# A decoder layer on eight cores: the first unit swapped, phase-change loads moved, output weights issued later

## The diff under test

The first head begins with its retention unit of block 0; its G chain runs during that unit and the merge of the two follows one unit later. Scores move to bank 5, and the chunks rotate through banks 0 to 3. The first head's R weights are loaded after tile 9, its G weights after tile 18 together with the third matrix. At the first phase change the first tiles, a gain row and the key block are loaded into places of memory that are free by then, ahead of the barrier, and TensorE and VectorE wait for the barrier only after their first tiles. The output weights `w_xo` (matrix 12) are issued after the five first tiles. At the second phase change the first feed-forward inputs are loaded when the last attention block begins, and the first residual tiles after half of the first up projection.

```diff
-        us += [(h, "G", 0), (h, "R", 0), (h, "G", 4), (h, "G", 1), (h, "R", 1)]
+        us += [(h, "R", 0), (h, "G", 0)] if h == 0 else [(h, "G", 0), (h, "R", 0)]
+        us += [(h, "G", 4), (h, "G", 1), (h, "R", 1)]
...
-        b = n % 3
-        if n >= 3:
-            pe.wait_ge(*drained(CHUNKS[n - 3]))
+        b = n % 4
+        if n >= 4:
+            pe.wait_ge(*drained(CHUNKS[n - 4]))
...
-            if last is not None:
-                pe.wait_ge(*d_AT(last))
+            free(5)
             for i in range(4):
-                mm = pe.matmul(out=bank(3)...
+                mm = pe.matmul(out=bank(5)...
...
             if hf:
-                free(5)
+                pe.wait_ge(*d_AT(u))
...
# GpSimd, opening
-            if n in (3, 10, 18):
-                load_w(pool, (3, 10, 18).index(n))
-        midcum(pool, 0)
+            if n == 9:
+                load_w(pool, 1)
+            if n == 18:
+                load_w(pool, 0)
+                load_w(pool, 2)
...
# GpSimd, end of the mixer
-        load_w(pool, 12)
+        for hf in range(2):
+            pool.wait_ge(*st_kv[hf]("MK", 1))
+        load_kv(pool, 0)
...
# SyncE, with the core of the last unit
+                sp.wait_ge(*st_m[0]((3, "R", 0)))
+                load_m(sp, MORD[0])
+                load_m(sp, MORD[1])
+                sp.dma_start(out=t2.gpost["g_post_mix"][:], ...)
+                sp.dma_start(out=t2.xs[:], in_=xin(16))...
+                load_r(sp, (0, 0))
...
# TensorE, attention
         pe.wait_ge(*ld_w[2](10))
+        last = UNITS[-1]
+        for hf in range(2):
+            pe.wait_ge(*out_read(last, hf))
         merged_t(MORD[0])
         merged_t(MORD[1])
+        for c in CHUNKS[-4:]:
+            pe.wait_ge(*drained(c))
+        pe.wait_ge(*d_AT(last))
         mo(MORD[0])
         merged_t(MORD[2])
         mo(MORD[1])
+        phase.others(pe, "pe", 1)
...
# GpSimd, attention
-        load_kv(0)
+        tiles("h", MORD[:5], lambda t: None)
         pool.dma_start(out=t2.Vp[:], ...)
         for r in range(NZ):
             pool.memset(t2.Zq[r][:], 0.0)...
-        tiles("h", MORD[:5], lambda t: None)
+        load_w(pool, 12)
         for n in range(1, NKV):
-            load_kv(n)
+            load_kv(pool, n)
...
# SyncE, attention
         for b in range(4):
+            if b == 3:
+                for n in (2, 3):
+                    sp.wait_ge(*st_h[n % 2](FORD[n]))
+                sp.wait_ge(*p_mm("mo", 3, 3))
+                load_h(sp, 0)
...
# SyncE, feed-forward
-        load_h(0)
         sp.dma_start(out=t3.g[:], ...)
+        sp.wait_ge(*p_up(0, FS[15]))
         for n in range(3):
             load_x(n)
```

More of the change, by code:

```diff
@@ L74, in __init__, with done, others @@
         self.of = {e: make("phase_" + e) for e in ("pe", "act", "dve", "pool", "sp")}
-    def end(self, engine, e, n):
+    def done(self, engine, e, n):
         engine.drain().then_inc(*self.of[e].up(n))
+    def others(self, engine, e, n):
         for o in self.of:
@@ L81, in end @@
                 engine.wait_ge(*self.of[o](n))
+    def end(self, engine, e, n):
+        self.done(engine, e, n)
+        self.others(engine, e, n)
 def _units():
@@ L116 @@
 UNITS = _units()
+FIRST = (0, "R", 0)
 CHUNKS = [("gal", j) for j in range(5)] + [("z", 0, j) for j in range(5)]
@@ L276, in emit @@
         t2.KTs = [ms([128, 8, 256], BF16) for _ in range(2)]
+        t2.m = [ms([128, D], BF16) for _ in range(2)]
+        t2.mT = [ms([128, 8, 128], BF16) for _ in range(2)]
+        t2.gpost = {"g_post_mix": ms([128, D], F32)}
+        t2.xs = ms([128, D], F32)
+        t2.x = [ms([128, D], F32) for _ in range(8)]
         t2.KV += [ms([128, 2, D], BF16) for _ in range(NKV - 4)]
@@ L279, in emit @@
         t2.Vp = ms([128, 2, D], BF16)
-        t2.x = [ms([128, D], F32) for _ in range(8)]
-        t2.m = [ms([128, D], BF16) for _ in range(2)]
-        t2.mT = [ms([128, 8, 128], BF16) for _ in range(2)]
         t2.tmp = [ms([128, D], F32) for _ in range(2)]
@@ L289, in emit @@
         t2.hf = [ms([128, 8, 128], BF16) for _ in range(2)]
-        t2.gpost = {n: ms([128, D], F32) for n in ("g_post_mix", "g_post_xa")}
+        t2.gpost["g_post_xa"] = ms([128, D], F32)
         t2.mx = ms([128, 12], F32)
@@ L294, in emit @@
         t2.Zq = [ms([128, 8, 128], BF16) for _ in range(NZ)]
-        t2.xs = ms([128, D], F32)
         t2.qTs = ms([128, 8, 128], BF16)
@@ L304, in emit @@
         UP0 = ms([128, 3, 8, 512], BF16)
+        t3.hT = ms([128, 4, 8, 128], BF16)
         t3.DN = ms([128, 7, 4, D], BF16)
         t3.uT = ms([128, 32, 512], BF16)
-        t3.hT = ms([128, 4, 8, 128], BF16)
         t3.x = [ms([128, D], F32) for _ in range(3)]
@@ L361, in pl @@
     def pl(c):
-        return PLACE[c] % 3
+        return PLACE[c] % 4
     def drained(c):
@@ L426, in gal_of, with k_seqs, v_seqs, tn @@
         return gal_rows(j, n)[:, 0:512] if j < 4 else gal_rows(j, n)[:, 512:640]
+    TILES = [(b, i) for b in range(5) for i in range(ntile(b))]
+    ST = (4, 0)
+    MORD = [ST] + TILES[:16]
+    FORD = TILES[:15] + [ST, (3, 3)]
+    SEQ_K = [(0, 1, 2), (3, 4, 5), (6, 7), ()]
+    SEQ_V = [[(0, 1, 2), (3, 4, 5), (6, 7), ()], [(8, 9, 10, 11), (12, 13, 14, 15), (), ()]]
+    def k_seqs(b, i):
+        return [8 * b + j for j in SEQ_K[i]] if b < 2 else []
+    def v_seqs(b, i):
+        return SEQ_V[b - 2][i] if b >= 2 else ()
+    def tn(t):
+        return 4 * t[0] + t[1]
     def pe_chunk(pe, c):
         n = PLACE[c]
-        b = n % 3
-        if n >= 3:
-            pe.wait_ge(*drained(CHUNKS[n - 3]))
+        b = n % 4
+        if n >= 4:
+            pe.wait_ge(*drained(CHUNKS[n - 4]))
         t = c[0]
@@ L498, in turn_G @@
             mm.then_inc(*p_T.up(u))
-            if last is not None:
-                pe.wait_ge(*d_AT(last))
+            free(5)
             for i in range(4):
-                mm = pe.matmul(out=bank(3)[:, i * 128:(i + 1) * 128], lhsT=m.ke[:, i * 128:(i + 1) * 128], rhs=m.qe[:, i * 128:(i + 1) * 128], start=True, stop=True)
+                mm = pe.matmul(out=bank(5)[:, i * 128:(i + 1) * 128], lhsT=m.ke[:, i * 128:(i + 1) * 128], rhs=m.qe[:, i * 128:(i + 1) * 128], start=True, stop=True)
             mm.then_inc(*p_S.up(u))
@@ L513, in scores_R @@
         def scores_R():
-            if last is not None:
-                pe.wait_ge(*d_AT(last))
+            free(5)
             pe.wait_ge(*a_qkT(u))
             for i in range(4):
-                mm = pe.matmul(out=bank(3)[:, i * 128:(i + 1) * 128], lhsT=m.qkT[:, i, 128:256], rhs=m.qkT[:, i, 0:128], start=True, stop=True)
+                mm = pe.matmul(out=bank(5)[:, i * 128:(i + 1) * 128], lhsT=m.qkT[:, i, 128:256], rhs=m.qkT[:, i, 0:128], start=True, stop=True)
             mm.then_inc(*p_S.up(u))
@@ L561, in turn_s @@
             kk = m.s_ke if a == "G" else m.s_kT
-            pe.wait_ge(*d_AT(last))
-            pe.matmul(out=bank(3)[:, 0:128].rearrange("p (j c) -> p j c", j=NSB), lhsT=kk[:], rhs=zq(), start=True, stop=True).then_inc(*p_S.up(u))
+            pe.matmul(out=bank(5)[:, 0:128].rearrange("p (j c) -> p j c", j=NSB), lhsT=kk[:], rhs=zq(), start=True, stop=True).then_inc(*p_S.up(u))
         def pair(p):
@@ L657, in act_mixer @@
         softplus(act, 0)
-        decays(act, 0)
-        expcum(act, (0, "G", 0))
         for n, u in enumerate(UNITS):
@@ L818, in act_period @@
         if u is not None:
-            if u[1:] == ("R", 0):
+            if u[1:] == ("R", 0) and u[0]:
                 expcum(act, (u[0], "G", 4))
@@ L831, in act_period @@
         if u is not None:
+            if u == FIRST:
+                decays(act, 0)
+                expcum(act, (0, "G", 0))
+            if u == (0, "G", 0):
+                expcum(act, (0, "G", 4))
             if u[1:] == ("G", 4):
@@ L860, in dve_mixer @@
         hT_copy(dve, 18)
-        scans(dve, 0)
         for n, u in enumerate(UNITS):
@@ L963, in mask @@
             prev = before_same(w)
-            bk = bank(3)
+            bk = bank(5)
             dve.wait_ge(*p_S(w))
@@ L1026, in stats, with merge @@
                 dve.scalar_tensor_tensor(out=dst, in0=po, scalar=x[:, 6:7], in1=G, op0=ALU.subtract, op1=ALU.mult).then_inc(*d_on.up(w, i))
-        def merge(hf):
+        def merge(w, hf):
             hw, a, b = w
@@ L1057, in dve_period @@
                    lambda: None if w[1] == "R" else after(0), lambda: after(1)]
-            if w[1] == "R":
-                mid += [lambda: merge(0), lambda: merge(1)]
+            if w[1] == "R" and w != FIRST:
+                mid += [lambda: merge(w, 0), lambda: merge(w, 1)]
+            if w == (0, "G", 0):
+                mid += [lambda: merge(FIRST, 0), lambda: merge(FIRST, 1)]
         elif w is not None:
@@ L1062, in dve_period @@
             mid = [lambda ps=ps: [states_s(p) for p in ps] for ps in ((0, 1), (2,), (3,), (4,), (5, 6), (7,))]
-            mid += [lambda: stats(0), lambda: merge(0)] if w[1] == "R" else [lambda: gla_out(0)]
```

(74 more changed lines are left out.)

## The computation

```python
m, s_gla, s_ret = mixer_block(rmsnorm(x, g_pre_mix), ...)
x = x + rmsnorm(m, g_post_mix)
x = x + rmsnorm(cross_attn(rmsnorm(x, g_pre_xa), mem_k, mem_v, w_xq, w_xo), g_post_xa)
hf = rmsnorm(x, g_pre_ffn)
x = x + rmsnorm(jnp.square(jax.nn.relu(hf @ w_up)) @ w_down, g_post_ffn)
# mixer_block: z = h @ w_in is split; log_alpha = log_sigmoid(ga_low @ w_gla_a2 + b) / 16
# o_g = rmsnorm(linear attention with decay log_alpha) * silu(gr)
# o_r = groupnorm(linear attention of rotated q, k with a fixed decay) * silu(rg)
# m = (sigmoid(gate_a) * o_g + sigmoid(gate_b) * o_r) @ w_mix_out
```

## The kernel as it stood

| | before |
|---|---|
| time, median of 3 | 1840.34 us (1838.9 to 1946.2) |
| profiled execution, time | 1839.98 us |
| span of the slowest core (core 1) | 1838.4 us |
| spans of the eight cores | 1823.5 to 1838.4 us |
| busy: TensorE, VectorE, ScalarE, GpSimd | 1477.7, 812.1, 622.2, 480.2 us |
| idle of TensorE before the input projections (L454) | 14.4 us |
| landing time of one 2 MB weight load, median of 8 | 18.5 us |
| mixer units, attention, feed-forward begin (TensorE) | 101.6, 886.2, 1355.2 us |

### One profiled run, no edit

The page is one execution under the profiler, slowest core; times in us unless marked ns, Lnnn a source line. Parts: engine busy times, 40 slices in busy tenths (PEclk is TensorE's granted clock), DMA queues, the critical chain, the costliest instruction groups (busy, mean ns, idle before and its releaser), DMA issues.

```text
span 1838.4 us, 28820 instructions; the slowest of 8 cores (1823.5 to 1838.4 us)
## 1 busy us (share of the span) xinstructions
PE 1477.7 (80%) x8940; PEld 806.8 (44%) x8940; DVE 812.1 (44%) x1605; ACT 622.2 (34%) x1220; POOL 480.2 (26%) x685
## 2 busy tenths in 40 slices
PE   2488897889778977997586777777459999999997
PEld 1245454445444544554243434433224444545453
DVE  2346566655666567656144444533123041313140
ACT  2434343434333343433235354433312031213030
POOL 1122233222423243323334334350410201110102
PEclk8679899999999999998788889887779999999999
DMA  8742226122602252348740816395699201111100
GB/s 186 186 92 74 68 66 107 41 75 83 109 25 87 94 80 44 118 103 139 199 97 22 167 59 106 113 142 111 108 210 157 69 23 53 57 41 47 63 24 35
DMA packets 105771, 169.13 MB, mean 92 GB/s; under 512 B 7636, under 2 KB 59860, under 8 KB 105624
## 3 DMA queue, kind: packets, MB, share of 16 engines
q0 software_dynamic: 36496, 61.94, 22.1%
q1 hardware_dynamic: 69128, 105.36, 17.9%
HBM read 182.54 MB, written 46.66 MB: 125 GB/s over the span
## 4 chain that ended last, share of the span: by engine, by line
PE 58%; DVE 11%; issue 9%; DMA 9%; ACT 6%; POOL 4%; POOLq 1%; DVEq 1%; SPq 1%; ACTq 0%; another core or an unknown queue 0%
PE ps L454 15%; PE ps L2039 13%; PE ps L2051 13%; PE ps L1404 4%; DMA t<-xp 2%; PE ps L459 2%; DMA xscr<-t 2%; PE ps L1434 2%; ACT t L719 2%; DVE t L993 1%; DVE t L881 1%; PE ps L1389 1%; DMA t<-mscr 1%; PE ps L585 1%; DVE t L921 1%
## 5 line engine op out<-in xcount | busy, mean ns | idle before, releaser
L454 PE MATMUL ps<-t 128*128 128x256 bf16 (+1 forms) x2720 | 459.1, 322 | 14.4 <-DVE t L933 6.4
L454 PEld LDWEIGHTS ps<-t 128*128 128x128 bf16 x2720 | 263.6, 100 | 174.8 <-issue 52.0
L2039 PE MATMUL ps<-t 128*128 128x384 bf16 (+1 forms) x1280 | 237.8, 349 | 20.4 <-DMA t<-hscr 20.4
L2051 PE MATMUL ps<-t 128*128 128x512 bf16 x1088 | 235.8, 379 | 1.8 <-DMA t<-w_dn 1.8
L1121 POOL TENSOR_SCALAR t<-t 128x1 f32<-128x1 f32 (+1 forms) x140 | 29.2, 209 | 690.0 <-ACT t L2072 398.4
L2039 PEld LDWEIGHTS ps<-t 128*128 128x128 bf16 x1280 | 125.6, 98 | 132.1 <-issue 22.9
L2051 PEld LDWEIGHTS ps<-t 128*128 128x128 bf16 x1088 | 106.5, 98 | 130.0 <-issue 2.2
L2085 DVE SCALAR_TENSOR_TENSOR t<-ps,t 128x384 bf16<-128x384 f32 (+1 forms) x160 | 97.4, 610 | 146.6 <-ACT t L2067 146.6
L1175 POOL TENSOR_TENSOR t<-t 128x512 f32<-128x512 f32 x64 | 82.3, 1287 | 305.4 <-DVE t L935 305.2
L786 ACT ACTIVATE t<-ps 128x512 f32<-128x512 f32 x136 | 80.5, 592 | 205.7 <-PE ps L454 202.5
L2067 ACT ACTIVATE t<-ps 128x384 bf16<-128x384 f32 (+1 forms) x160 | 85.3, 533 | 177.4 <-PE ps L2039 150.4
(11 more groups left out here) (161 smaller groups left out, 1908.2 us busy)
## 6 DMA issues: line engine op xcount, KB each, us to landing
t<-xp SPq DMA_DIRECT2D x32, 512.0 KB, 6.4
t<-w_inh POOLq DMA_DIRECT2D x8, 2048.0 KB, 18.5
xscr<-t SPq DMA_DIRECT2D x17, 512.0 KB, 5.6
t<-xscr SPq DMA_DIRECT2D x17, 512.0 KB, 3.8
t<-sgla SPq DMA_DIRECT2D x16, 512.0 KB, 8.0
oglas<-t SPq DMA_DIRECT2D x16, 512.0 KB, 3.0
t<-sret SPq DMA_DIRECT2D x16, 512.0 KB, 8.1
orets<-t SPq DMA_DIRECT2D x16, 512.0 KB, 3.0
```

What stands on the lines that cost most here:

```text
L454: mm = pe.matmul(out=bank(b)[:, off:off + w], lhsT=m.hT[:, k, c0 + i * 128:c0 + (i + 1) * 128], rhs=sl[:, k, w0:w0 + w], start=(k == 0), s ...
L2039: mm = pe.matmul(out=bank(r % 4)[:, 0:nt].rearrange("p (i t) -> p i t", i=T), lhsT=w[:, k, (f % 4) * 128:(f % 4) * 128 + 128], rhs=t3.hT[: ...
L2051: mm = pe.matmul(out=PSD[2 + n % 2][:, hf * 512:(hf + 1) * 512], lhsT=t3.uT[:, f, i * 128:(i + 1) * 128], rhs=w_dn_piece(f // 4)[:, f % 4, ...
```

## Forecast, written ahead of the run

TensorE was taken to bound most of the kernel but to wait for data at three seams. Gains of 15 (opening) + 4 (fourth bank) + 2 (first change) + 9 (second change) = 30 us gave 1811 us, range 1795 to 1829.

## On the chip

The kernel needs nearly the same time, 0.49% less.

The changed kernel takes 1829.74 us (median of 5, 1828.4 to 1831.7) against 1839.55 us of the kernel before in the same call: ratio 0.9951, 95% interval 0.9938 to 0.9963. That is 10 us of the 30 forecast, and 0.7 us above the range. Some executions took several per cent longer, with a lower granted clock on the cores of one die; the ratios, and the times of the experiments, leave them out. The profiled execution took 1831.7 us, with spans of 1813.9 to 1830.2 us on the eight cores.

What follows compares the result with a forecast made beforehand.

Steps and rivals of the forecast that it cites:

- opening: Start of the kernel: earlier x tiles and the vanished wait behind the scans give 17 us, less perhaps 2; credited 15 us.
- fourth bank: Projections: a fourth bank takes part of the 14.4 us that L454 idles, 5.2 of them already counted; credited 4 us.
- first change: First phase change: nearly all of 18.76 us idling goes, but the first attention projection still waits for output weights; credited 2 us.
- second change: Second phase change: of 20.41 us idling, the 7.73 us load and its issue go, GpSimd's drain stays; credited 9 us.
- The tile stream: Opening: with the first gated unit's matrix sent after the last tile, the x tiles end about 12 us earlier.
- The 5.2 us wait of TensorE behind the scans: Opening: with the retention unit first, scans run beside TensorE, so its 5.2 us before L454 goes.
- The side that was feared: Both postponed matrices arrive late; first gated unit and first attention projection each wait some 20 us, giving 1845 us.

## Afterwards

### Why the prediction was wrong

The forecast was 1811 us; the kernel takes 1829.74. Most of what it said would disappear did disappear; it failed in what waits next. By the stage means the sum 19 (opening and fourth bank) + 2 (first change) + 9 (second change) came out as 7.5 + 6.0 - 3.3 = 10.2 us.

**Second phase change: counted as a gain of 9 us, worth nothing.** The step was: the load of the feed-forward inputs and its issue go, TensorE then starts as soon as GpSimd's drain (its entry into the barrier) ends, and those 9 us stay. It does start then: feed-forward starts 9.5 us after GpSimd's first load behind the barrier before, and at the same moment after (means 1330.5 and 1330.8 us). But all of the down weights are issued behind that barrier too, and the last lands some 71 us after it, before and after. Before, TensorE came to its last piece 9.5 + 57.4 (up projection) + 6 (28 matmuls of 0.22 us) = 73 us after that first load, just behind the landing (core 1 already waited 1.8 us); 9.8 us earlier it stands in front of it. Feed-forward went from 481.9 to 491.9 us: 6.0 to 9.4 us of waiting for `w_dn` a core, and a slower clock around it. The stream of down weights behind the barrier takes the whole earlier start back and is the main cause of the shortfall. Two runs of one call show it: with the inputs loaded behind the barrier again, feed-forward takes 482.1 us and the kernel 1828.2 us; with the early inputs and only half of the down weights loaded, 481.7 us and 1820.5 us. The load that I priced hid a stream of nine loads that I never looked at.

The clock's part: on core 7 the granted clock was 0.74 in the 20 us that hold the wait and 1.00 at the same place before, so between its two levels of 1.2 and 2.4 GHz TensorE was partly at the lower one after it had stood idle for `w_dn`, and was busy 3.5 us longer for the same matmuls. The Trainium skill, "TensorE: Matmul & The Clock Gate", Part 1, says the same of the cause: the throttled state is the default and activity releases it; by that rule, with which the 0.74 agrees, a short wait costs more than its length.

**Opening and fourth bank: 15 + 4 us counted, 7.5 gained.** Three terms were mis-sized. The tile stream was put at 12 us and the opening shrank by 9.8: right in kind, since the weight load that went with the first tiles is gone from them (between 20 and 40 us a tile landed in 17.4 us before and in 7.0 after); what held back the rest was not tried. The 5.2 us wait of TensorE behind the scans was said to go; it moved, and 5.18 us stand in front of the retention unit's scores instead, because ScalarE's copy for them is queued behind the decays of the gated units. And the fourth bank, credited with 4 us, costs 5.5 in the units, a miss of nearly the same size: with three banks and the scores back in bank 3 the units take 762.4 us instead of 767.9 (in the time of the whole kernel the two are not clearly apart). I took the idle time of the chunks as a price and did not ask what the bank was taken from: the scores went into a bank of the state updates, which now wait for the mask 15.1 us. With three banks and the new order the units are 3.2 us shorter than before (765.6 to 762.4); what won these was not tried apart. Sum: 9.8 + 3.2 - 5.5 = 7.5 us.

**First phase change: 2 us counted, 6.0 gained.** The mechanism was right: the idle time in front of the first merged tile went (18.76 to 3.97 us on the slowest cores), and TensorE then waits 15.8 to 19.6 us for the output weights, issued only behind the five tiles. The size was off: I put that issue at 912 us, and it was at 902.65. Putting the weights back in front of the barrier gained 3.1 us in this stretch, so their late place cost little: in front of it, GpSimd's drain holds the barrier until they have landed. Of the 13.5 us that the first attention projection is earlier, 10.3 are left at GpSimd's first load behind the second barrier; the 3.2 us in between are no more than two profiles of one kernel differ (from that projection to the first up projection the changed kernel took 412.5 us, and 409.2 us when it was profiled again).

**The side that was feared did not come.** The forecast named as the way to 1845 us that the first gated unit and the first attention projection each wait some 20 us for their late weights. No core waits more than 0.5 us for those of the gated unit; the 15.8 to 19.6 us for the others came, but behind tiles that start earlier.

### What to carry to other kernels

When a load is moved so that a phase can start earlier, list everything else that the phase needs and from when each of it is counted: a stream that starts at a barrier takes back whatever the phase gains on that barrier. An idle time is the price of a resource only after one has asked who holds that resource now and what will wait for it. And before more is started ahead of a barrier, look at which engine's drain will wait for it.

### What the runs showed of the hardware that I had not expected

GpSimd's drain lasts until its own loads have landed. With `w_xo` issued before the first barrier it took 22.89 us and ended 0.7 us behind the landing of the last load in its queue; at the second barrier of the changed kernel it took 24.04 us on the slowest core, with up weights that take up to 34.9 us to land issued ahead of it. In the eight profiles of this case the chain of waits at the second barrier runs through this drain on 34 of 64 cores, and on each of them it ended 1.6 to 1.7 us behind the landing of the last up weights (last issue and longest landing time added). So the up weights in front of the barrier set when feed-forward can start there, and the down weights behind it set when that start begins to pay. The issues themselves look short: that of `w_xo` is 0.97 us of GpSimd's time and the weights land 26.7 us after it. The Trainium skill, "Perfetto Trace Analysis", section "DMA Instruction — SWDGE (GPSIMD)", says that the profiled end of such an issue is the end of the descriptors and not of the data; these two numbers agree.

A short wait in front of dense matmuls cost more than its length: 7.1 us of waiting for `w_dn` on core 7 came with 3.5 us more of busy time. Over the eight cores the waits are 7.4 us on average and feed-forward is 9.9 us longer.
